# Quartered gate projections, another order of the first expert loads, and other steps from the output product to the choice of experts, in a fused decoder block

**Profile.** The page is one execution under the profiler, slowest core; times in us unless marked ns, Lnnn a source line. Parts: engine busy times, 40 slices in busy tenths (PEclk is TensorE's granted clock), DMA queues, the critical chain, the costliest instruction groups (busy, mean ns, idle before and its releaser), DMA issues.

```text
span 1281.2 us, 18814 instructions
## 1 busy us (share of the span) xinstructions
PE 1195.1 (93%) x8161; PEld 668.6 (52%) x8161; DVE 337.1 (26%) x615; ACT 144.5 (11%) x263; POOL 55.3 (4%) x120
## 2 busy tenths in 40 slices
PE   4999999999999999999989998979999999999896
PEld 2887678776545445454434434345344455444442
DVE  2273433538521212112111211111112112121113
ACT  0241310012110000010100000000000000100002
POOL 6000120111000000000000000000000000000000
PEclk9999999999999999999999999989999999999999
DMA  9933443559899999999999999999999999999994
GB/s 362 340 133 131 159 171 133 199 191 378 359 388 424 424 424 424 424 426 424 426 425 423 427 426 422 425 421 424 417 425 425 426 424 426 425 423 427 425 423 196
DMA packets 67332, 467.40 MB, mean 365 GB/s; under 512 B 4838, under 2 KB 6816, under 8 KB 34212
## 3 DMA queue, kind: packets, MB, share of 16 engines
q1 hardware_dynamic: 65664, 462.06, 87.7%
q0 software_dynamic: 1136, 3.69, 0.9%
q10 hardware_dynamic: 436, 0.29, 0.1%
HBM read 464.96 MB, written 1.06 MB: 364 GB/s over the span
## 4 chain that ended last, share of the span: by engine, by line
PE 71%; DMA 13%; SPq 10%; DVE 2%; ACT 2%; issue 1%; POOL 0%; DVEq 0%; POOLq 0%
PE PS L1594 25%; PE PS L1646 13%; PE PS L1299 11%; SPq L414 10%; DMA ring<-in_exp_w_up 6%; DMA VM_t<-in_exp_w_up 5%; PE PS L1567 4%; PE PS L1575 3%; PE PS L1519 2%; DMA ring<-in_w_ada 2%; PE PS L1446 1%; PE PS L1639 1%; PE PS L1296 1%; PE PS L1506 1%; PE PS L1596 1%
## 5 line engine op out<-in xcount | busy, mean ns | idle before, releaser
L1594 PE MATMUL PS<-ring,GAB_t 128*64 128x256 f32 (+1 forms) x2416 | 380.3, 461 | 18.3 <-DMA ring<-in_exp_w_up 13.6
L1594 PEld LDWEIGHTS PS<-ring,GAB_t 128*64 128x64 f32 x2416 | 178.8, 138 | 189.8 <-issue 124.2
L1646 PE MATMUL PS<-ring,PR_t 128*64 128x512 f32 x832 | 188.7, 594 | 15.2 <-ACT PR_t L724 14.7
L1299 PE MATMUL PS<-hT_t,ring 128*128 128x256 f32 x608 | 137.9, 383 | 0.0
L1299 PEld LDWEIGHTS PS<-hT_t,ring 128*128 128x128 f32 x608 | 113.2, 190 | 18.4 <-issue 2.5
L1646 PEld LDWEIGHTS PS<-ring,PR_t 128*64 128x64 f32 x832 | 61.9, 136 | 107.9 <-issue 102.3
L1151 DVE TENSOR_SCALAR PR_t<-PS 128x256 f32<-128x256 f32 x64 | 27.2, 424 | 233.7 <-PE PS L1596 233.7
L1141 DVE TENSOR_SCALAR PR_t<-PS 128x512 f32<-128x512 f32 x32 | 22.1, 692 | 250.8 <-PE PS L1596 250.8
L1078 DVE TENSOR_TENSOR PR_t<-PS,GAB_t 64x512 f32<-64x512 f32 x32 | 21.9, 684 | 210.4 <-PE PS L1646 210.4
L1567 PEld LDWEIGHTS PS<-QK_t,hT_t 128*128 128x128 f32 x512 | 59.9, 196 | 18.6 <-issue 18.1
L1567 PE MATMUL PS<-QK_t,hT_t 128*128 128x128 f32 x512 | 62.9, 282 | 6.2 <-issue 5.9
(11 more groups left out here) (328 smaller groups left out, 932.0 us busy)
## 6 DMA issues: line engine op xcount, KB each, us to landing
ring<-in_exp_w_gate SPq DMA_DIRECT2D x52, 2048.0 KB, 31.8
ring<-in_exp_w_down SPq DMA_DIRECT2D x52, 2048.0 KB, 33.2
ring<-in_exp_w_up SPq DMA_DIRECT2D x50, 2048.0 KB, 32.9
ring<-in_w_ada SPq DMA_DIRECT2D x12, 2048.0 KB, 9.0
ring<-in_w_in SPq DMA_DIRECT2D x10, 2048.0 KB, 14.5
extra_half<-in_exp_w_up SPq DMA_DIRECT2D x7, 2048.0 KB, 31.7
extra_half<-in_exp_w_gate SPq DMA_DIRECT2D x6, 2048.0 KB, 31.1
extra_half<-in_exp_w_down SPq DMA_DIRECT2D x6, 2048.0 KB, 34.2
```

The source lines that it names most:

```text
L1299: last = M.matmul(PS[:, 4 + i % 4, 0:T], w[:, k, c0:c0 + P], x[:, k, :], start=(k == 0), stop=(k == k_all - 1))
L1594: last = M.matmul(o, x[:, s, :], quarters(chunk(mat, s))[:, js, h, :], start=(s == 0), stop=False, tile_position=(0, 64 * h))
L1646: last = M.matmul(PS[64 * h:64 * h + 64, 3, :], hidT[:, q, 64 * f:64 * f + 64], chunk(mat, 4 * (q // 2) + 2 * f + q % 2)[:, 512 * h:512 * ...
```

**Timings so far.**

- time, median of 3: 1285.75 us (1283.91 to 1286.79)
- the profiled execution's own time: 1282.94 us
- span of its profile: 1281.2 us
- TensorE busy: 1195.1 us (93%)
- VectorE busy: 337.1 us (26%)
- ScalarE busy: 144.5 us (11%)
- DMA: 467.40 MB, mean 365 GB/s
- TensorE's mean granted clock: 0.99

**Reference program.**

```python
mod = silu(c) @ w_ada + b_ada            # shift1, scale1, gate1, shift2, scale2, gate2
h   = rms_norm(x, norm1_g) * (1 + scale1) + shift1
p_rwkv, q, k, v, g_a, g_b = split(h @ w_in)
y_a = rwkv7_mixer(p_rwkv, ...) @ w_branch_a      # chunked delta rule, 8 heads of 64
y_b = moba_attention(q, k, v) @ w_branch_b       # causal attention, 8 heads of 64
x   = x + gate1 * ((sigmoid(g_a) * y_a + sigmoid(g_b) * y_b) @ w_out)
h2  = rms_norm(x, norm2_g) * (1 + scale2) + shift2
logits = h2 @ router_w + router_b                # 32 experts
top_v, top_i = top_k(logits, 4); top_w = softmax(top_v)
for e in range(32):                              # w_gate, w_up, w_down: 1024 x 1024 each
    gt, up = min(h2 @ w_gate[e] + b_gate[e], 7), clip(h2 @ w_up[e] + b_up[e], -7, 7)
    y += comb[:, e] * (((up + 1) * gt * sigmoid(1.702 * gt)) @ w_down[e] + b_down[e])
out = rms_norm(x + gate2 * y, normf_g)
```

**Change tried.** The projection tiles of the two chunks are issued in quarters at other places, one reciprocal is cut in two, and the SyncE program issues the first ten expert loads in another order and with other waits. In the output product the second half of the last 128 tokens is computed in two 256-column parts, with the first four steps of that row group together; a release (`out_half`) stands after them. The last part's square is summed by ScalarE. The residual is brought into PSUM by ScalarE and not by a product with the identity. The mask of chosen experts comes from `match_replace` and a comparison, and no index is computed.

```diff
 # SyncE: order and waits of the first ten expert loads
+            sp.wait_ge(sem["y_read"], TT)
+            load_half(1, 0)
+            load_half(2, 0)
+            load_half(2, 1)
             wait_multiplied(U_WB)
             load_half(0, 0)
-            sp.wait_ge(sem["y_read"], TT)
-            load_half(1, 0)
             sp.wait_ge(sem["yf_ready"], 1)
-            for m in (2, 3):
-                load_half(m, 0)
-                load_half(m, 1)
+            load_half(3, 0)
+            load_half(3, 1)
             wait_multiplied(U_WA)
             load_half(0, 1)
+            sp.wait_ge(sem["out_half"], 1)
+            load_half(1, 1)
             wait_multiplied(U_OUT + 1)
-            load_half(1, 1)
             load_half(4, 0)
-            sp.wait_ge(sem["pos_full"], 1)
+            sp.wait_ge(sem["logits_full"], TT)
+            sp.wait_ge(sem["h2_ready"], 2 * TT)
+            sp.wait_ge(sem["sum_begun"], TT)
             load_half(4, 1)
 # ScalarE: norm of the second half, residual into PSUM
-                act.wait_ge(sem["ss2_ready"], a + 1)
-                nc.scalar.activation(rstd2[:, a:a + 1], ss2[:, a:a + 1], ACT.Sqrt, bias=eps_rms, scale=1.0 / D).then_inc(sem["rms2_ready"], 1)
+                    act.wait_ge(sem["x3_ready"], 1)
+                    link(nc.scalar.activation(PR_t[:, 1024:1280], x3[:, 1, 768:1024], ACT.Square, accum_out=ss2last))
+                    nc.scalar.activation(rstd2[:, 1:2], ss2last, ACT.Sqrt, bias=ss2bias, scale=1.0 / D).then_inc(sem["rms_ready"], 1)
...
+                nc.scalar.activation(PS[:, 4 + 2 * a:6 + 2 * a, :], x3[:, a, :].rearrange("p (h n) -> p h n", h=2), ACT.Copy).then_inc(sem["sum_begun"], 1)
 # VectorE: the reciprocal in two parts
-            link(V.reciprocal(SIGf, SIGf))
-            read_tiles(AFTER_CHUNKS + 2, AFTER_CHUNKS + 4)
+            link(V.reciprocal(SIGf[:, 0:512], SIGf[:, 0:512]))
+            read_tiles(AFTER_CHUNKS + 2, AFTER_CHUNKS + 3)
+            link(V.reciprocal(SIGf[:, 512:1024], SIGf[:, 512:1024]))
+            read_tiles(AFTER_CHUNKS + 3, AFTER_CHUNKS + 4)
 # VectorE: after the output product
-                for h in range(2):
...
+                for h, c0, w in ((0, 0, 512), (1, 512, 512)) if a == 0 else ((0, 0, 512), (1, 512, 256), (1, 768, 256)):
...
+                    link(V.tensor_tensor(mixed[:, s], PS[:, 3 - quarter, 0:w] if w == 256 else PS[:, 4 + 2 * a + h, :], gate1b[:, s], ALU.mult))
+                    last = V.tensor_tensor(x3[:, a, s], x3[:, a, s], mixed[:, s], ALU.add)
 # VectorE: the choice of experts
-                link(V.max_index(IX[:, a, :], M8[:, a, :], L2[:, a, :]))
-            V.tensor_copy(IXF, IX[:, :, 0:TOPK])
-            V.tensor_tensor(EX, M8[:, :, 0:TOPK], M8[:, :, 0:1].broadcast_to([P, 2, TOPK]), ALU.subtract).then_inc(sem["top_ready"], 1)
-            dve.wait_ge(sem["top_ready"], 1)
-            for a in range(TT):
-                last = V.tensor_tensor(OH[:, a], iota32.unsqueeze(1).broadcast_to([P, TOPK, NE]), over(IXF[:, a, :], NE), ALU.is_equal)
-            link(last)
-            V.tensor_reduce(MSK, OH.rearrange("p a k e -> p a e k"), AX_X, ALU.add).then_inc(sem["chosen_ready"], 1)
+                link(V.memset(M8[:, a, TOPK:8], 3.4e38))
+                link(V.match_replace(LEFT[:, a, :], M8[:, a, :], L2[:, a, :], -3.4e38))
+            V.tensor_tensor(MSK, LEFT, L2, ALU.not_equal).then_inc(sem["chosen_ready"], 1)
+            V.tensor_tensor(EX, L2, M8[:, :, 0:1].broadcast_to([P, 2, NE]), ALU.subtract).then_inc(sem["top_ready"], 1)
+            dve.wait_ge(sem["chosen_ready"], 1)
             dve.wait_ge(sem["top_exp"], 1)
+            link(V.tensor_tensor(EX, EX, MSK, ALU.mult))
             link(V.tensor_reduce(SM, EX, AX_X, ALU.add))
 # TensorE: tiles ahead of waits
+            tile(AFTER_PT, (0, 3))
             pe.wait_ge(sem["att_ready"], 1)
...
-            run(AFTER_PT, AFTER_PV)
+            tile(AFTER_PT, (3, 8))
...
-                    if q < 3:
-                        tile(at, ((0, 3), (3, 6), (6, 8))[q])
+                    tile(at, (2 * q, 2 * q + 2))
...
-                    tile(at + 2 + (k - 1) // 2, half[(k - 1) % 2])
+                        if k == 1:
+                            tile(at + 2, (2 * g, 2 * g + 2))
+                    if k > 1:
+                        tile(at + 2 + (k - 1) // 2, half[(k - 1) % 2])
...
+                tile(at + 4, (4, 6))
                 pe.wait_ge(sem["level_read"], level_index(c, 5, "N", 1) + 1)
...
-                tile(at + 4, half[1])
+                tile(at + 4, (6, 8))
 # TensorE: the output product
+            M.matmul(PS[:, 7, :], ident[:, 0:64].bitcast(BF16), maskU_t[:, :].bitcast(BF16), start=True, stop=True)
...
+            for h in range(2):
+                mix(0, h, range(KC)).then_inc(sem["mix_done"], 1)
+            mix(1, 0, range(4))
+            for c0 in (0, 256):
+                last = mix(1, 1, range(4), c0, 256)
+            last.then_inc(sem["out_half"], 1)
+            mix(1, 0, range(4, KC)).then_inc(sem["mix_done"], 1)
+            for c0 in (0, 256):
+                mix(1, 1, range(4, KC), c0, 256).then_inc(sem["mix_done"], 1)
...
-                if a == 0:
-                    begin_sum(0)
-
-            begin_sum(1)
```

More of the change, by code:

```diff
@@ L169, in block_kernel @@
         ss3half = small[:, 84:88].rearrange("p (a h) -> p a h", a=TT)
+        ss2quarter, ss2last, ss2bias = small[:, 88:89], small[:, 89:90], small[:, 90:91]
         QUARTERS = ((0, 0), (0, 1), (1, 0), (1, 1))
@@ L251, in block_kernel @@
         L2, M8 = QK_t[:, 0:64].rearrange("p (a e) -> p a e", a=2), QK_t[:, 64:80].rearrange("p (a e) -> p a e", a=2)
-        IX = QK_t[:, 80:96].bitcast(U32).rearrange("p (a e) -> p a e", a=2)
-        IXF, EX = (QK_t[:, o:o + 8].rearrange("p (a e) -> p a e", a=2) for o in (96, 104))
         SM = QK_t[:, 112:114]
-        OH = QK_t[:, 128:384].rearrange("p (a k e) -> p a k e", a=2, k=TOPK)
+        EX, LEFT = (QK_t[:, o:o + 64].rearrange("p (a e) -> p a e", a=2) for o in (128, 192))
         MSK = QK_t[:, 384:448].rearrange("p (a e) -> p a e", a=2)
@@ L281, in block_kernel @@
                     bada_rest_loaded mod_read yb_read scratch_written mod_bcast norm2_loaded
-                    z_full z_read mix_done ss2_ready rms2_ready h2_ready h2T_full h2T_read
+                    z_full z_read mix_done h2_ready h2T_full h2T_read
                     logits_full top_ready top_exp scale2_ready chosen_ready comb_ready pos_full combT_full combT_ready bias_loaded late_loaded
                     pool_chain dve_chain act_chain
-                    gathering_ready weighted_ready pt_full pt_read cnt_full gather_full gather_read out_read combined sel_ready
+                    gathering_ready weighted_ready pt_full pt_read cnt_full gather_full gather_read out_read out_half sel_ready
                     gate_first up_first down_first gate_done up_half_done up_done down_done t1_ready sg_ready up_read hid_ready hidT_full hidT_read
@@ L289, in block_kernel @@
                     ov_out ov_comb ov_place ov_gathering ov_uread
-                    out_first y_ready y_squared y_normed ss3_ready rms3_ready rstd3_ready act_result dve_result result_stored""".split():
+                    x3_ready sum_begun out_first y_ready y_squared y_normed ss3_ready rms3_ready rstd3_ready act_result dve_result result_stored""".split():
             sem[n] = ctx.enter_context(nc.semaphore(n))
@@ L361, in wait_multiplied @@
                 else:
-                    sp.wait_ge(sem["mix_done"], 2 * TT)
+                    sp.wait_ge(sem["mix_done"], 2 * TT + 1)
             def load_unit(u):
@@ L689, in _ @@
             for a in range(TT):
-                act.wait_ge(sem["ss2_ready"], a + 1)
-                nc.scalar.activation(rstd2[:, a:a + 1], ss2[:, a:a + 1], ACT.Sqrt, bias=eps_rms, scale=1.0 / D).then_inc(sem["rms2_ready"], 1)
+                if a == 0:
+                    act.wait_ge(sem["ss_ready"], 2)
+                    nc.scalar.activation(rstd2[:, 0:1], ss2[:, 0:1], ACT.Sqrt, bias=eps_rms, scale=1.0 / D).then_inc(sem["rms_ready"], 1)
+                else:
+                    act.wait_ge(sem["ss_ready"], 3)
+                    act.wait_ge(sem["x3_ready"], 1)
+                    link(nc.scalar.activation(PR_t[:, 1024:1280], x3[:, 1, 768:1024], ACT.Square, accum_out=ss2last))
+                    nc.scalar.activation(rstd2[:, 1:2], ss2last, ACT.Sqrt, bias=ss2bias, scale=1.0 / D).then_inc(sem["rms_ready"], 1)
+                nc.scalar.activation(PS[:, 4 + 2 * a:6 + 2 * a, :], x3[:, a, :].rearrange("p (h n) -> p h n", h=2), ACT.Copy).then_inc(sem["sum_begun"], 1)
                 for b in range(2):
@@ L997, in _ @@
                 V.tensor_tensor(zT[:, m, :], za[:, m % 2, :], GAB[:, 8 + m, :], ALU.add).then_inc(sem["z_read"], 1)
-                if m == 2:
+                if m == 5:
                     take_rest(0, slice(0, 96))
@@ L1012, in _ @@
             for a in range(TT):
-                for h in range(2):
```

(45 more changed lines are left out.)

**Outcome.** Change in run time: +1.2%.

| | before | after |
|---|---|---|
| time, median | 1284.83 us (4 runs, 1283.73 to 1286.79) | 1300.49 us (4 runs, 1298.11 to 1302.25) |
| ratio to before | | 1.0125, 95% interval 1.0112 to 1.0138 |
| span of the profiled execution | 1281.2 us | 1296.4 us |
| VectorE starts on z | 298.04 us | 304.44 us |
| end of the output product | 337.2 us | 349.8 us |

The account below looks back on a forecast made before the run. From about 358 us weight traffic was taken as the bound (DMA share 1.01, 424 GB/s), the end moving with the first buffer release. 1285.75 - 4.5 + 0.5 = 1281.75 us; predicted 1281.8 us, range 1278.0 to 1285.3 us.

Parts of the forecast that it names:

- The end moves by as much as the first release of an expert buffer moves; filling the ten buffers sooner brings nothing: Expert phase: the eleventh load waits for TensorE's first release at 356.17 us, and all bytes behind it take unchanged time.
- The quartered tiles and the split reciprocal bring 4.5 us of the 6.3 us of waits: TensorE's waits before the R tile, in levels, attention transposes and behind the long reciprocal: 6.3 us filled, 4.5 us counted.
- From the output product to the first expert 0.5 us are lost: Output product to first expert: no gain expected, 0.5 us lost as backlog and added quarter products outweigh narrower last steps.
- VectorE arriving late: Output product's last quarters: third bank ends about 3.5 us before the last, not 6.9; VectorE needs four 0.69 us steps.
- moving the residual into PSUM by ScalarE fits in its idle time: Between output product and first expert: ScalarE takes over this work within its idle time; no separate cost was counted.
- The choice of experts without indices saves 1.1 us, and the later sum of exponentials gives back 0.4 us: Choice of experts: about 1.1 us saved without indices, 0.4 us given back because the sum now follows the mask.
- The early expert loads share the DMA engines with the broadcast vectors: Before the gating of z: early loads delay the broadcast modulation vectors, so VectorE starts late; only in the 1286.8 us case.
- its strongest way to the other side: Shared DMA engines and output-product backlog give back 4.5 us and 1 us more: 1286.8 us; slower by over 0.2%: chance 0.05.
- the backlog behind the output product: VectorE late at the last quarters; with late gating of z, together gives back 4.5 us and 1 us more.

**Why the prediction was wrong.**

The main cause of the outcome is the new place of the first expert loads: 6 MB issued at 273.8 to 276.2 us, ahead of GpSimd's twelve smaller broadcast and bias loads. With the old order put back in the changed kernel the time fell from 1300.5 to 1282.95 us; with the new order alone in the kernel before it rose by 25 us to 1308.9 us. With the new order kept but held until GpSimd's loads had landed it was 1281.27 us.

- *The end moves by as much as the first release of an expert buffer moves; filling the ten buffers sooner brings nothing.* Right, within what one execution differs from another. The release came 14.67 us later and the span grew by 15.2 us; over all kernels tried the time from the release to the end was 924.6 to 929.9 us. With the first loads issued 24 us later than in the changed kernel nothing was lost.
- *The quartered tiles and the split reciprocal bring 4.5 us of the 6.3 us of waits.* Right, and the size too: the z product (with w_branch_a) began 4.46 us earlier, and with this part alone the release came 4.21 us earlier. In medians it is 3 us (1280.85 against 1283.89 us), inside the noise of those runs. The clearest sign in the time is the changed kernel with the old first loads and its clock kept up: 3.8 us faster than before (1279.98 against 1283.82 us).
- *From the output product to the first expert 0.5 us are lost.* The sign was right, the size and the reason not: from the end of the output product to the release it was 2.1 us. The prediction put the loss down to VectorE arriving late, and said that moving the residual into PSUM by ScalarE fits in its idle time. It does, but the products that it replaces had kept TensorE busy. Without them, and with the old first loads, TensorE waited 2.05 us for the second half of h2 (the second norm's result) and 1.3 us for the mask, and its granted clock fell to 0.50. With unused products of the same length put in their place the time was 1279.98 us, not 1282.95, and this stretch took 18.75 us, not 21.07 (before: 18.95). At full clock the new steps thus gain 0.2 us there, and lose 0.3 us in the output product itself (27.9 us, not 27.6): nothing in sum.
- *The choice of experts without indices saves 1.1 us, and the later sum of exponentials gives back 0.4 us.* Right in sum, at full clock: from the end of the logits to the gathering it was 3.4 us with the unused products in place, and 4.0 before. (In the changed kernel it was 3.6 us, 1.26 and 2.30 against 2.30 and 1.70 before, with the clock at 0.50 in the second part.)
- *The early expert loads share the DMA engines with the broadcast vectors.* This is the step that failed. The prediction had the mechanism, but as its strongest way to the other side, priced at 5.5 us in all with the backlog behind the output product, within a chance of 0.05 of slower; the sum had no term for it. It cost about 17.5 us (1300.5 against 1282.95 us). In the trace of before GpSimd's loads had 60.7% of the DMA engines' time, since SyncE's queue ran low behind the output weights. That was no property of the loads but of the gap. Once the gap was filled, and with larger packets than those of the projection weights (11.6 KB on average, not 4), GpSimd's share fell to 25.6%, norm_g (the second norm's weights, 512 KB) took 21.8 us, not 11.7, and the last bias load 32.8 us, not 11.1. And VectorE's program has both in the way of the gating of z (the gated sum of the two branches), which reads neither: norm_g ahead of its first part (TensorE waited 6.9 us), the biases, by a ScalarE copy of 1.9 us and a VectorE subtraction of 2.3 us, behind its sixth (4.6 us more). The prediction had only the first. Behind the two gaps the granted clock fell to 0.50 and 0.51, which accounts for some 2 us in the z product and most of some 3 us in the output product. That the loss would go too if VectorE took these steps behind the gating is argued from the program and was not run.

A first repair of the theory failed as well: that the delay grows with the bytes ahead, so that one early load of 2 MB would cost nothing. It took 1293.9 us, with norm_g landing 24.4 us after its issue. It is the occupation of the other queue while the small loads are under way that counts, not the 2 or 6 MB ahead; how much of it is due to the larger packets stays open.

**What to carry to other kernels.**

A load that is moved forward into a stretch where the DMA engines look partly idle may take the gap that small loads on another queue live on; look up who waits for those loads, by its operands or only by the order of its program, and in what share of the engines' time they ran, before calling the new load free. Bulk loads with slack can be held behind the landing of the small ones: here 24 us of delay cost nothing and gave back 19 us. And when products are taken off TensorE between two waits, count the clock too: 2 us of unused products in each of two gaps were worth 3 us.

**What the runs showed of the hardware.**

- Two queues with work got nearly the same number of packets (137 and 131 in 5 us, then 163 and 163), so the queue with large packets had three quarters of the engines' time in the first of these stretches (76.8% against 24.2%). While its packets were of 4 KB, the other had 45.3% (284 to 285 us, changed kernel).
- The granted clock went to 0.50 from 340 to 344 us, behind a stretch whose longest wait was 2.05 us (in the changed kernel with the old first loads).
- Part of the spread between executions lies far behind the change, between 840 and 960 us. With the loads held behind GpSimd's, the profiled execution took 1286.04 us against a median of 1281.27 us; in that stretch its clock was 0.93 and its DMA rate 405 GB/s. Against it stands the profiled execution of the changed kernel with the old first loads and the unused products, 1280.9 us:

```profile
840.00:960.00 120.00, 105.71 (x712) 53.97 (x709) 20.04 (x45) 8.82 (x19) 0.83 (x4) 0.93 0.97 405
```

```profile
840.00:960.00 120.00, 109.58 (x769) 55.38 (x764) 21.47 (x47) 9.14 (x21) 0.82 (x4) 0.96 1.01 421
```

16 GB/s less over 120 us is 1.9 MB, or 4.5 us at 424 GB/s. It goes with the length of the expert phase: from the release to the end the two executions with 403 and 405 GB/s here took 929.4 and 929.9 us, the six others, with 414 to 423 GB/s, 924.6 to 927.6. What sets off the dip was not tried, and that the three runs near 1288 us of the kernel before with the quartered tiles alone had it is a guess.
